# Third feed-forward stage, second half: seven block products of blended operands in place of eight for gate and up

**Trace summary.** The page is one execution under the profiler, slowest core; times in us unless marked ns, Lnnn a source line. Parts: engine busy times, 40 slices in busy tenths (PEclk is TensorE's granted clock), DMA queues, the critical chain, the costliest instruction groups (busy, mean ns, idle before and its releaser), DMA issues.

```text
span 2110.7 us, 32243 instructions
## 1 busy us (share of the span) xinstructions
PE 2023.9 (96%) x13718; PEld 1707.6 (81%) x13718; DVE 1396.9 (66%) x1826; ACT 676.9 (32%) x918; POOL 244.5 (12%) x286
## 2 busy tenths in 40 slices
PE   8999988887999999999999999999999999989998
PEld 7888985554888888886798888889888888868998
DVE  6887553333888599356579668738866874666565
ACT  6554421111421211245532112124211212464343
POOL 1000002321100010400121000031100104001000
PEclk9999999999999999999999999999999999999999
DMA  9646769999656565332136455435645544315674
GB/s 282 213 171 204 249 256 391 412 408 402 202 184 188 154 200 161 109 100 66 41 100 201 139 169 180 127 109 151 197 138 166 180 137 123 120 47 159 182 195 123
DMA packets 384124, 387.19 MB, mean 183 GB/s; under 512 B 18041, under 2 KB 351342, under 8 KB 371566
## 3 DMA queue, kind: packets, MB, share of 16 engines
q1 hardware_dynamic: 355438, 304.31, 44.5%
q0 software_dynamic: 27952, 79.77, 11.4%
q10 hardware_dynamic: 592, 1.05, 0.1%
HBM read 430.68 MB, written 1.05 MB: 205 GB/s over the span
## 4 chain that ended last, share of the span: by engine, by line
PE 79%; DVE 10%; DMA 7%; ACT 2%; issue 1%; POOL 1%; SPq 0%; DVEq 0%; POOLq 0%; ACTq 0%
PE B L2037 23%; PE B L2039 23%; PE B L2038 23%; DMA WB<-in_w 5%; PE B L2497 2%; DVE R L858 2%; PE B L2867 1%; DVE HF L1241 1%; PE B L2532 1%; PE B L2841 1%; DMA W<-in_w 1%; PE B L2852 1%; DVE hL L1229 1%; DVE LO0R L847 1%; DMA W<-in_w,ROWS 0%
## 5 line engine op out<-in xcount | busy, mean ns | idle before, releaser
L2037 PE MATMUL B<-hH,HI 128*128 128x512 f32 x992 | 388.3, 391 | 0.8 <-DVE LO L847 0.8
L2039 PE MATMUL B<-hH,LO 128*128 128x512 f32 x992 | 386.2, 389 | 0.0
L2038 PE MATMUL B<-hL,HI 128*128 128x512 f32 x992 | 386.0, 389 | 0.0
L935 DVE SCALAR_TENSOR_TENSOR MACC<-MADW,CS,MACC 128x1024 f32<-128x1024 f32 x224 | 277.4, 1279 | 7.9 <-DMA MADW<-in_ada_w 2.4
L1596 ACT ACTIVATE HI<-RAW 128x2048 fp32r<-128x2048 f32 (+3 forms) x112 | 181.6, 1621 | 199.7 <-PE B L2039 160.7
L1819 ACT ACTIVATE T<-B 128x512 f32<-128x512 f32 (+1 forms) x88 | 48.0, 545 | 596.3 <-PE B L2039 596.1
L847 DVE TENSOR_TENSOR LO<-RAW,HI 128x2048 fp32r<-128x2048 f32 (+3 forms) x112 | 215.0, 1920 | 16.1 <-ACT HI L1596 12.8
L2037 PEld LDWEIGHTS B<-hH,HI 128*128 128x128 f32 x992 | 186.2, 188 | 39.8 <-DVE LO L847 1.0
L2039 PEld LDWEIGHTS B<-hH,LO 128*128 128x128 f32 x992 | 186.2, 188 | 39.0
L2038 PEld LDWEIGHTS B<-hL,HI 128*128 128x128 f32 x992 | 186.3, 188 | 38.1
L1332 DVE SCALAR_TENSOR_TENSOR XC<-B,MOD,XC 128x256 f32<-128x256 f32 x136 | 60.6, 479 | 195.3 <-PE B L2039 195.1
(11 more groups left out here) (528 smaller groups left out, 4735.5 us busy)
## 6 DMA issues: line engine op xcount, KB each, us to landing
MADW<-in_ada_w POOLq DMA_DIRECT2D x128, 512.0 KB, 3.7
RAW<-in_ffn_w_gu SPq DMA_DIRECT2D x120, 512.0 KB, 5.1
W<-in_w SPq DMA_DIRECT2D x31, 1024.0 KB, 10.8
WB<-in_w SPq DMA_DIRECT2D x28, 1024.0 KB
WA<-in_w SPq DMA_DIRECT2D x17, 1024.0 KB, 10.4
RAW<-in_ffn_w_down SPq DMA_DIRECT2D x36, 384.0 KB, 3.7
RAW<-in_ffn_w_down SPq DMA_DIRECT2D x36, 320.0 KB, 4.2
WAHEAD<-in_w SPq DMA_DIRECT2D x11, 1024.0 KB, 14.7
```

Of the source, the lines that this page charges most:

```text
L935: ins = V.scalar_tensor_tensor(MACC[:, v, :], MADW[n % 2][:], c, MACC[:, v, :], ALU.mult, ALU.add)
L2037: mm(o, wh, xh, start=first, stop=False, **more)
L2038: mm(o, wh, xl, start=False, stop=False, **more)
L2039: return mm(o, wl, xh, start=False, stop=last, **more)
```

**Old kernel.**

| what | value |
|---|---|
| time, median of three (lowest to highest) | 2112.32 us (2111.98 to 2114.6) |
| span of the profiled execution | 2110.7 us |
| PE busy | 2023.9 us, 96% |
| DVE busy | 1396.9 us, 66% |
| ACT busy | 676.9 us, 32% |
| MADW load (512 KB), issue to landing | 3.7 us |
| DVE reduction that closes a modulation sum (MADT<-MACC) | 2286 ns |
| ACT Silu of 128x512 (T<-B) | 598 ns |
| DVE T<-B,T of 128x256 | 424 ns |

**Computes.**

```python
def swiglu(h, w_gu, w_down):
    g, u = jnp.split(h @ w_gu, 2, axis=-1)
    return (jax.nn.silu(g) * u) @ w_down
...
        mx = jnp.split(jax.nn.silu(c) @ ada_w[layer] + ada_b[layer], N_MOD, axis=-1)
        x = x + 0.5 * mx[2][:, None] * swiglu(modulate(rms_norm(x), mx[0], mx[1]), ffn1_w_gu[layer], ffn1_w_down[layer])
        ctx = ctx + 0.5 * mc[2][:, None] * swiglu(modulate(rms_norm(ctx), mc[0], mc[1]), ffn1_w_gu[layer], ffn1_w_down[layer])
```

**Patch.** In the second half of the third stage the gate and up tiles of a chunk are taken as a 2x2 matrix of quarters (128x512 each: gate or up, first or second four tiles of the depth), and the tokens as two halves of 128 per set. Seven block products of 12 matmuls with 256 columns, and one more matmul that marks the bank, take the place of 48 matmuls with 512 columns. The blended activations are made once, during the first half's last five down chunks (`blend`); the blended weights (`weight_sums`, `high_sums`, `low_sums`) are made for each chunk on VectorE and ScalarE, which also copy and add the partial products. The modulation units move: none is left on the eleven chunks, eight stand on the down chunks after them, and eight move into the fourth stage (ONE_UNITS). The helpers for slots, buffers and views are left out below.

```diff
@@ -27,10 +27,12 @@
 N_MOD = 9
 MOD_W = D
 MOD_PLAN = [(0, m) for m in range(2, N_MOD)] + [(1, m) for m in range(N_MOD)]
-PLAN_FROM = (0, 6, 11, 16)
+PLAN_FROM = (0, 6, 11, 15, 16)
 SIX_SUMS_AT = {(0, 5): 0, (0, 9): 1, (1, 0): 2, (1, 3): 3, (1, 7): 4, (1, FT_HALF + 1): 5}
 FIVE_SUMS_AT = {(0, 5): 0, (0, 9): 1, (1, 0): 2, (1, 5): 3, (1, 9): 4}
-SUMS_AT = (SIX_SUMS_AT, FIVE_SUMS_AT, FIVE_SUMS_AT)
+FOUR_SUMS_AT = {(0, 4): 0, (0, 8): 1, (0, FT_HALF + 3): 2, (1, FT_HALF + 5): 3}
+ONE_SUM_AT = {(0, 8): 0}
+SUMS_AT = (SIX_SUMS_AT, FIVE_SUMS_AT, FOUR_SUMS_AT, ONE_SUM_AT)
 TURN_AT = [{(h, j + 1): g for (h, j), g in at.items()} for at in SUMS_AT]
 FIVE_UNITS = {(h, j): [KT * 3 * h + 2 * (j - 1), KT * 3 * h + 2 * j - 1] for h in range(2) for j in range(1, KT + 1)}
 FIVE_UNITS.update({(0, FT_HALF + i): [2 * KT + i] for i in range(KT)})
@@ -38,7 +40,12 @@
 SIX_UNITS.update({(0, FT_HALF + i): [20 + i] for i in range(4)})
 SIX_UNITS.update({(1, j): [26 + 2 * j, 27 + 2 * j] for j in range(1, FT_HALF)})
 SIX_UNITS[1, 0] = [24, 25, 26, 27]
-UNITS_AT = (SIX_UNITS, FIVE_UNITS, FIVE_UNITS)
+FOUR_UNITS = {(0, j): [2 * (j - 1), 2 * j - 1] for j in range(1, FT_HALF)}
+FOUR_UNITS.update({(0, FT_HALF + i): [20 + i] for i in range(4)})
+FOUR_UNITS.update({(1, FT_HALF): [24], (1, FT_HALF + 1): [25], (1, FT_HALF + 2): [26, 27], (1, FT_HALF + 3): [28],
+                   (1, FT_HALF + 4): [29, 30], (1, FT_HALF + 5): [31]})
+ONE_UNITS = {(0, j): [j - 1] for j in range(1, KT + 1)}
+UNITS_AT = (SIX_UNITS, FIVE_UNITS, FOUR_UNITS, ONE_UNITS)
 MODT = N_MOD * KT
 ADA_W = 512
 ADA_GROUPS = [ADA_W]
...
+SEVEN = (2,)
...
+                   for i, where in enumerate(BLEND_AT)]
+        BLEND = [[nc.alloc_sbuf_tensor_at(f"BLEND{i}{side}", [P, 4, S], F32R, offset=x) for side, x in enumerate(where)]
+                 for i, where in enumerate(BLEND_AT)]
         assert union + 1024 * 83 + 3 * LINE <= nc.sbuf_usable_end, (union + 1024 * 83 + 3 * LINE - nc.sbuf_usable_end)
...
@@ -671,13 +772,15 @@
                     else:
                         ins.then_inc(E["acc_ready"], 1)
-            def even_squares(sets):
+            def even_squares(sets, beside={}):
                 for k in range(EVEN):
                     pool.wait_ge(E["x_ready"], t.next("x_ready"))
                     ins = square_into(k, 0, sets * S, k == 0)
                     if k < EVEN - 1:
                         link(ins)
+                        if k in beside:
+                            mod_weights(*beside[k])
                 ins.then_inc(E["acc_ready"], 1)
                 t.n["x_ready"] += sets * (KT - EVEN)
@@ -695,10 +798,17 @@
                     ins.then_inc(E["acc_ready"], 1)
                     t.n["x_ready"] += KT - EVEN
-            def after_ffn(sets):
+            def after_ffn(sets, beside={}):
                 t.n["x_ready"] += KT
-                even_squares(sets)
+                even_squares(sets, beside)
+            def last_weights(f, n):
+                pool.wait_ge(E["sums_used"], sums_before(f) + SUMS * FT_HALF)
+                mod_weights(n - 8, n - 4)
+                after_ffn(2, {0: (n - 4, n - 3), 1: (n - 3, n - 1), 2: (n - 1, n)})
             def ada_weights(n0, n1, fresh=None):
@@ -812,10 +922,18 @@
             even_squares_in_turn()
             mod_weights(units[1] + 2, units[2])
             after_ffn(2)
-            mod_weights(units[2], len(MOD_PLAN) * KT)
-            pool_tables(len(MOD_PLAN) * KT)
-            after_ffn(2)
+            if 2 in SEVEN:
+                mod_weights(units[2], units[3] - 8)
+                last_weights(2, units[3])
+                pool_tables(units[3])
+            else:
+                mod_weights(units[2], units[3])
+                pool_tables(units[3])
+                after_ffn(2)
+            pool.wait_ge(E["pool_done"], 4)
+            mod_weights(units[3], units[3] + 2)
             even_squares(1)
+            mod_weights(units[3] + 2, units[4])
...
@@ -1346,6 +1464,112 @@
                 if both:
                     norm(l, shift, scale, 1, [prep] if third else [], {})
+            def blend(f, step):
+                (h5, l5), (h4, l4), (h7, l7) = ([blended(x) for x in pair_] for pair_ in BLEND_F)
+                low5, low4, low7 = (blended(pair_[1]) for pair_ in BLEND)
+                made5, made4, made7 = (blended(pair_[0][:].bitcast(F32)) for pair_ in BLEND)
+                high, low_ = hH[:].bitcast(F32), hL[:].bitcast(F32)
+                b12_low = corner(HF32[1], 0, 1)
+                if step == 0:
+                    ve.wait_ge(E["mod_summed"], PLAN_FROM[f] + BLENDS - 1)
+                    V.tensor_tensor(l5, corner(high, 0, 0), corner(high, 0, 1), ALU.subtract)
+                    link(V.tensor_tensor(h5, corner(low_, 0, 0), corner(low_, 0, 1), ALU.subtract))
+                    V.tensor_tensor(l5, l5, h5, ALU.add).then_inc(E["mixed_ready"], 1)
+                    t.next("mixed_ready")
+                elif step == 1:
+                    ve.wait_ge(E["mixed_ready"], t.n["mixed_ready"])
+                    V.tensor_tensor(l4, l5, corner(high, 1, 1), ALU.add)
+                    link(V.tensor_tensor(h4, corner(low_, 1, 1), corner(low_, 1, 0), ALU.subtract))
+                    link(V.tensor_tensor(l4, l4, corner(high, 1, 0), ALU.subtract))
+                    V.tensor_tensor(l4, l4, h4, ALU.add).then_inc(E["mixed_ready"], 1)
+                    t.next("mixed_ready")
+                    ve.wait_ge(E["mixed_high"], mixed_before(f) + step)
+                    V.tensor_tensor(low5, l5, made5, ALU.subtract).then_inc(E["mixed_low"], 1)
+                elif step == 2:
+                    V.tensor_tensor(l7, corner(high, 1, 1), corner(high, 0, 1), ALU.subtract)
+                    link(V.tensor_tensor(h7, corner(low_, 1, 1), corner(low_, 0, 1), ALU.subtract))
+                    V.tensor_tensor(l7, l7, h7, ALU.add).then_inc(E["mixed_ready"], 1)
+                    t.next("mixed_ready")
+                    ve.wait_ge(E["mixed_high"], mixed_before(f) + step)
+                    V.tensor_tensor(low4, l4, made4, ALU.subtract).then_inc(E["mixed_low"], 1)
+                elif step == 3:
+                    ve.wait_ge(E["mixed_ready"], t.n["mixed_ready"])
+                    link(V.scalar_tensor_tensor(b12_low, l7, -1.0, corner(high, 0, 0), ALU.mult, ALU.subtract))
+                    V.tensor_tensor(b12_low, b12_low, corner(low_, 0, 0), ALU.subtract).then_inc(E["mixed_ready"], 1)
+                    t.next("mixed_ready")
+                    ve.wait_ge(E["mixed_high"], mixed_before(f) + step)
+                    V.tensor_tensor(low7, l7, made7, ALU.subtract).then_inc(E["mixed_low"], 1)
+                else:
+                    ve.wait_ge(E["mixed_high"], mixed_before(f) + step)
+                    V.tensor_tensor(corner(hL, 0, 1), b12_low, corner(high, 0, 1), ALU.subtract).then_inc(E["mixed_low"], 1)
+            def weight_sums(f, u):
+                s = t.take()
+                ve.wait_ge(raw_loaded[s], t.at(f"fill{s}") * 32)
+                raw = RAW[s][t.lo_at[s]]
+                base, made = sums_before(f), 3 * u
+                one, two, four = (SUM[(made + i) % PAIRS] for i in range(3))
+                if u >= 2:
+                    ve.wait_ge(E["sums_used"], base + 3 * (u - 2) + 2)
+                V.tensor_tensor(one[:], quarter(raw, 2), quarter(raw, 3), ALU.add).then_inc(E["mixed_ready"], 1)
+                V.tensor_tensor(quarter(raw, 2), quarter(raw, 2), quarter(raw, 0), ALU.add).then_inc(E["mixed_ready"], 1)
+                ve.wait_ge(E["mixed_ready"], t.next("mixed_ready"))
+                V.tensor_tensor(two[:], one[:], quarter(raw, 0), ALU.add).then_inc(E["mixed_ready"], 1)
+                if u >= 2:
+                    ve.wait_ge(E["sums_used"], base + 3 * (u - 2) + 3)
+                ve.wait_ge(E["mixed_ready"], t.next("mixed_ready", 2))
+                V.tensor_tensor(four[:], two[:], quarter(raw, 1), ALU.add).then_inc(E["mixed_ready"], 1)
+                t.next("mixed_ready")
+                return s
+            def low_quarters(s):
+                ve.wait_ge(hi_done[s], t.next(f"split{s}"))
+                ve.wait_ge(E["mixed_ready"], t.n["mixed_ready"])
+                at = t.lo_at[s]
+                V.tensor_tensor(LO[s][at][:], RAW[s][at][:], HI[t.hi[s]][t.hi_at[s]][:].bitcast(F32), ALU.subtract)\
+                    .then_inc(lo_done[s], 1)
+            def low_sums(f, u):
+                for i in range(3):
+                    n = 3 * u + i
+                    ve.wait_ge(E["mixed_high"], mixed_before(f) + BLENDS + n + 1)
+                    V.tensor_tensor(SUM_LO[n % PAIRS][:], SUM[n % PAIRS][:], SUM_HI[n % PAIRS][:].bitcast(F32), ALU.subtract)\
+                        .then_inc(E["mixed_low"], 1)
+            def seven_gate_up(f):
+                N, seen = FT_HALF, FT_HALF * SEVEN.index(f)
+                for u in range(N + 1):
+                    gate, up = T[(u - 1) % 2], T[2 + (u - 1) % 2]
```

(262 more changed lines are left out.)

1 line of the change is left out of this document (added).

**Predicted.** The prediction took TensorE to bound the third stage. From 2112.3 us it took 7.5 gained and added 2.4 (blends), 1.6 (modulation load) and 8.5 (fourth stage): 2117.3, predicted as 2117 us, between 2103 and 2126.

**After the run.** The edit cost 1.8% of the run time.

The changed kernel takes 2151.0 us (median of five runs, 2149.51 to 2152.41) against 2113.74 us beside it: ratio 1.0177, 95% interval 1.0165 to 1.019. It is 37.3 us slower, above the predicted range.

What follows compares the result with a forecast made beforehand.

Steps and rivals of the forecast that it cites:

- The arithmetic of TensorE: Third stage's eleven new chunks: 85 matmuls take 9.6 us instead of 48 in 10.9, 1.24 us less each, 13.7 us in all.
- A loop through Silu, the copies and the split: New chunks, third stage: leftover product, Silu, copies and split delay TensorE's next chunk; with handoffs 10.2 us period, 7.5 us gained.
- The blends crowd the splits: Last down chunks of the third stage's first half: 17 blending operations of 1.2 us crowd the splits, costing 2.4 us.
- The first modulation load behind the eleven chunks: After the third stage's eleven new chunks: this load waits for the last weight sum, costing 1.6 us.
- The fourth stage loses about 8.5 us: Fourth stage: units add 6.0 us; TensorE waits to turn the sum closed by the eighth in 4.6 us; about 8.5 us.
- What the sum left out: The sum is the forecast's total over third and fourth stages: 2112.3 - 7.5 + 2.4 + 1.6 + 8.5 = 2117.3 us.
- The strongest rival named: Chunks run at TensorE's 9.6 us, surrounding stalls hide, only fourth stage's loss remains: 2107 us; chance of faster 0.28.

**Why the prediction was wrong.**

The main cause of the outcome is the plan of the modulation sums that came with the change, not the block products. With the plan alone, and eight products as before, the kernel took 2148.87 us, 34.7 us over the kernel before; with the block products and every turn put later it took 2119.77 us, 31.2 us under the changed kernel. The plan let TensorE turn a sum at the chunk right behind the one in which VectorE closes it. The text on the kernel before says that it too turns a sum one chunk later; its plan in fact left at least one chunk between in the third stage, and its turns start 7.9 us or more after the sums are closed. In the changed kernel TensorE reached all five turns before the sum was closed (20.6 us of waits), and once waited 5.8 us more, because the turn's bank was also the next down chunk's and VectorE read it only behind a first step of the blended activations and a split.

Point by point:

- *The arithmetic of TensorE, 13.7 us less over eleven chunks.* Right to within 0.6 us: TensorE ran without a rest there, and chunks follow each other after 9.69 us in place of 10.88, 13.1 us less over eleven.
- *A loop through Silu, the copies and the split stretches the chunk to 10.2 us, so that only 7.5 us arrive.* The loop is there, but half a microsecond shorter. VectorE's splits start 9.69 us apart (1677.72 and 1687.41 us) and wait about 1 us for ScalarE's copy; the second of them ends at 1689.70 us, and the next chunk's first weight load begins at 1689.75. The loop just closes in time; the half microsecond of handoffs that the sum added was not there.
- *The blends crowd the splits in the first half's last down chunks, 2.4 us.* With the turns later that place showed two waits of 0.9 us in all (the trace has 16 blending operations of 1.2 us, not 17). Beside an early turn the same blending made the wait of 5.8 us, which was not foreseen.
- *The first modulation load behind the eleven chunks costs 1.6 us.* VectorE waited 2.2 us for that load, but what TensorE lost there, 4.1 us, came from another load: that of the third down chunk, which waits for the slot of the weight sums. With that slot kept out of use for two more chunks the wait was 1.0 us, but 3.1 us of other waits on VectorE came behind it, and the time fell by 0.85 us, within the scatter.
- *The fourth stage loses about 8.5 us to the eight units and the turn.* Right in mechanism; that the size fits is partly luck. The stage took 8.8 us longer (207.8 against 199.0), with one wait of 6.8 us for the closed sum. A chunk with a unit took VectorE 5.7 us (its units start at 1966.58 and 1972.30 us), not 6.0, so less of the loss came from the units; about 2 us came from the lower clock (estimated as below), which the sum did not hold.
- *What the sum left out.* First, this step failed: the wait at an early turn was priced in the fourth stage, but the same plan table put the third stage's four turns one chunk behind their closings too, and the sum put these at nothing. They cost 2.9, 2.9, 2.1 + 5.8 and 5.9 us, 19.6 us in all. Second, the clock: at each long wait TensorE was granted half of it for some microseconds, 1.2 instead of 2.4 GHz. Third, two loads of 512 KB began 0.4 us ahead of a small copy in the mixer, which landed in up to 5.8 us instead of 2.3, a wait of 3.2 us. With those loads moved behind that place the mixer was 3.0 us shorter.

The account: 13.1 us gained, 34.7 us of new waits, and 15.7 us that remain of the 37.3. The lower clock is of that size. From the third stage to TensorE's last matmul the changed kernel's trace has 54.4 us at half clock, and TensorE is busy in 39.6 of them; the kernel before has 6.8 us, busy in 4.4. Half of the busy time is lost, 19.8 against 2.2 us, so an estimate of 17.6 us, about 2 us more than remains. It was not taken away by itself in any run, only together with the waits. The kernel before had its full clock (1.00, third from the right) nearly throughout its third stage, where the changed kernel has 0.96:

```profile
1432.00:1800.00 368.00, 367.27 (x1819) 309.10 (x1818) 259.79 (x268) 88.68 (x88) 42.77 (x50) 1.00 0.50 153
```

The strongest rival named was that the chunks run at TensorE's own 9.6 us and the stalls around them hide, for 2107 us. Its first half happened, its second did not. With later turns and later loads the kernel still took 2116.61 us, ratio 1.0013 (1.0004 to 1.0023). The fourth stage, with the eight units moved into it, still takes 205.6 us, 6.6 us over before, and the end of the third stage still waits 4.4 us for the chunk loaded into the sums' slot. Whether the block products win with those units placed elsewhere was not tried.

**What to carry to other kernels.**

When a change frees an engine by moving other work, price the moved work at every place where it lands, not only at the one that looks tightest: look up who waits for its last step, and leave as much room between that step and the wait as the old place had. Where the engine with the work to do runs its program in order, a short reading that frees a bank should stand ahead of long preparations: here it stood behind them and cost 5.8 us (the other order was not tried). An isolated run of the moved work alone, without the new algorithm, told at once which of the two had cost the time.

**What the runs showed of the hardware.**

A wait cost more than its length here. After the wait of 2.94 us that ended at 1546.3 us TensorE was granted 0.50 of its clock from 1547 to 1552 us, and its 512-column matmuls started 0.427 us apart (1547.53, 1547.96, 1548.38) instead of 0.227 us; from 1554.7 us on they were back at 0.227. In the changed kernel half the clock was granted at each of the five early turns, at the wait of 4.1 us for a split and at that of 3.2 us for the small copy, and once in the mixer (from 1849.1 us) behind no new wait; why it fell there is open. The kernel before has none of it in the third stage and in the mixer, and up to its last matmul one such stretch in the fourth stage, at a wait of 4.2 us that both kernels have. The Trainium skill, "TensorE: Matmul & The Clock Gate", section "Wait — 56ns, not 53.3ns?", gives 426.7 ns from start to start at N = 512 in the cold state and 215.7 ns in the warm one: the trace agrees on the first (0.427 us) and has 0.227 us for the second, so here the measurement decides.
